# One 512-column matmul for h_hi and h_lo in the last four feed-forwards of a two-block float32 network

## What was changed

In feed-forwards 2 to 5 (the last four; stage number 3 and up), h_hi and h_lo lie side by side in one tile, and for each weight tile of the gate and up products w_hi meets both in one matmul of 512 columns, w_lo meets h_hi in one of 256 columns as before. The gate and up products get a PSUM bank each. w_hi*h_lo then stands in the second half of the bank. ScalarE copies that half to SBUF, VectorE adds the first half to it, and Silu and the multiplication read the sums. All other products read the same values through the views h_hi and h_lo.

```diff
-        h_hi = sb("h_hi", [P, KT, SEQ], F32R)
-        h_lo = sb("h_lo", [P, KT, SEQ], F32R)
+        h_both = sb("h_both", [P, KT, 2, SEQ], F32R)
+        h_hi, h_lo = h_both[:, :, 0, :], h_both[:, :, 1, :]
...
+        def paired_product(pe, out_bank, g0, i=0, norm=None):
+
+            slot = g0 % RING
+            pe.wait_ge(lo_ready, g0 + 1 + RING * i)
+            mm = None
+            for k in range(KT):
+                w = slice(k * P, (k + 1) * P)
+                if norm is not None:
+                    pe.wait_ge(h_lo_done, KT * norm + k + 1)
+                pe.matmul(out_bank[:, :], w_hi[:, slot, w],
+                          h_both[:, k, :, :].rearrange("p s t -> p (s t)"), start=k == 0, stop=False)
+                mm = pe.matmul(out_bank[:, 0:SEQ], w_lo[:, slot, w], h_hi[:, k, :], start=False,
+                               stop=k == KT - 1)
+            mm.then_inc(panel_used, 1)
...
+        PAIRED = 3
+        both = region(0, 2, 2, SEQ)
...
+        def pair_banks(f):
+
+            return (bank[4 + f % 2], bank[6 + f % 2]) if f else (bank[0], bank[1])
...
                 if s0 + f >= 2:
                     pe.wait_ge(hidden_done, s0 + f - 1 + 2 * i)
-                channel_product(pe, up_bank(f)[:, 0:SEQ], g, i,
-                                norm=STAGES.index(("ffn", n)) if f == 0 else None)
+                if at >= PAIRED:
+                    for j, out_bank in enumerate(pair_banks(f)):
+                        paired_product(pe, out_bank, g + j, i, norm=at if f + j == 0 else None)
+                    return
+                channel_product(pe, up_bank(f)[:, 0:SEQ], g, i, norm=at if f == 0 else None)
                 channel_product(pe, up_bank(f)[:, SEQ:2 * SEQ], g + 1, i)
...
-                act.wait_ge(panel_used, base + (3 * f + 1 if f else 2) + RING * i)
-                act.activation(ffn_buf[:, f % 2, :], up_bank(f)[:, 0:SEQ],
-                               ACT.Silu).then_inc(silu_done, 1)
+                if paired:
+                    if s0 + f >= 2:
+                        act.wait_ge(hidden_done, s0 + f - 1 + 2 * i)
+                    for j, b in enumerate(pair_banks(f)):
+                        act.wait_ge(panel_used, base + (3 * f + j if f else 1 + j) + RING * i)
+                        act.activation(both[:, f % 2, j, :], b[:, SEQ:2 * SEQ],
+                                       ACT.Copy).then_inc(second_half, 1)
+                    act.wait_ge(pair_added, 2 * (paired_before(n) + f + 2 * i) + 1)
+                    act.activation(ffn_buf[:, f % 2, :], both[:, f % 2, 0, :], ACT.Silu).then_inc(silu_done, 1)
+                else:
+                    act.wait_ge(panel_used, base + (3 * f + 1 if f else 2) + RING * i)
+                    act.activation(ffn_buf[:, f % 2, :], up_bank(f)[:, 0:SEQ],
+                                   ACT.Silu).then_inc(silu_done, 1)
...
+            def add_pair(f, i):
+
+                for j, b in enumerate(pair_banks(f)):
+                    dve.wait_ge(second_half, 2 * (paired_before(n) + f + 2 * i) + j + 1)
+                    dve.tensor_tensor(both[:, f % 2, j, :], b[:, 0:SEQ], both[:, f % 2, j, :],
+                                      ALU.add).then_inc(pair_added, 1)
+
             def hidden(f, i=0, between=None):
 
+                if paired:
+                    add_pair(f, i)
+                    dve.wait_ge(pair_added, 2 * (paired_before(n) + f + 2 * i) + 2)
                 dve.wait_ge(silu_done, s0 + f + 1 + 2 * i)
                 if s0 + f >= 2:
                     dve.wait_ge(f_lo_done, s0 + f - 1 + 2 * i)
-                dve.tensor_tensor(ffn_buf[:, 2 + f % 2, :], ffn_buf[:, f % 2, :],
-                                  up_bank(f)[:, SEQ:2 * SEQ], ALU.mult).then_inc(hidden_done, 1)
+                up = both[:, f % 2, 1, :] if paired else up_bank(f)[:, SEQ:2 * SEQ]
+                dve.tensor_tensor(ffn_buf[:, 2 + f % 2, :], ffn_buf[:, f % 2, :], up,
+                                  ALU.mult).then_inc(hidden_done, 1)
```

More of the change, by code:

```diff
@@ L327, in build_program, with paired_before @@
         f_lo_done = sem("f_lo_done")
+        PAIRED = 3
+        both = region(0, 2, 2, SEQ)
+        second_half = sem("second_half")
+        pair_added = sem("pair_added")
+        def paired_before(n):
+            return FT * sum(STAGES.index(("ffn", j)) >= PAIRED for j in range(n))
+        def pair_banks(f):
+            return (bank[4 + f % 2], bank[6 + f % 2]) if f else (bank[0], bank[1])
         def up_bank(f):
@@ L334, in ffn_pe @@
             base, s0 = FIRST[("ffn", n)], FT * n
+            at = STAGES.index(("ffn", n))
             def up(f, i=0):
@@ L372, in ffn_act @@
             base, s0 = FIRST[("ffn", n)], FT * n
+            paired = STAGES.index(("ffn", n)) >= PAIRED
             def hidden(f, i=0):
-                act.wait_ge(panel_used, base + (3 * f + 1 if f else 2) + RING * i)
-                act.activation(ffn_buf[:, f % 2, :], up_bank(f)[:, 0:SEQ],
-                               ACT.Silu).then_inc(silu_done, 1)
+                if paired:
[11 more added lines that the diff above has]
+                                   ACT.Silu).then_inc(silu_done, 1)
                 act.wait_ge(hidden_done, s0 + f + 1 + 2 * i)
@@ L1891, in mix3_act @@
                 act.wait_ge(attended_turned, b + 1)
-                act.activation(h_hi[:, 2 * b:2 * b + 2, :].rearrange("p k t -> p (k t)"),
-                               bank[4 + b][:, :], ACT.Copy).then_inc(m3_hi, 1)
+                act.activation(h_hi[:, 2 * b:2 * b + 2, :],
+                               bank[4 + b][:, :].rearrange("p (k t) -> p k t", k=2), ACT.Copy).then_inc(m3_hi, 1)
             act_panels(act, M3 + 16, 5)
@@ L1972, in mix3_dve @@
                 r = slice(2 * b, 2 * b + 2)
-                dve.tensor_tensor(h_lo[:, r, :].rearrange("p k t -> p (k t)"), bank[4 + b][:, :],
-                                  h_hi[:, r, :].bitcast(F32).rearrange("p k t -> p (k t)"),
+                dve.tensor_tensor(h_lo[:, r, :], bank[4 + b][:, :].rearrange("p (k t) -> p k t", k=2),
+                                  h_hi[:, r, :].bitcast(F32),
                                   ALU.subtract).then_inc(m3_lo, 1)
```

## The program it belongs to

```python
D_MODEL = 1024
SEQ = 256
D_FF = ((8 * D_MODEL // 3 + 127) // 128) * 128      # 2816

def swiglu(h, w_gate, w_up, w_down):
    return (jax.nn.silu(h @ w_gate) * (h @ w_up)) @ w_down
...
    for i in range(DEPTH_2):
        x = x + MACARON_WEIGHT * swiglu_2(rmsnorm(x, norm_g[i, 0]),
                                        ffn_w_gate[i, 0], ffn_w_up[i, 0], ffn_w_down[i, 0])
        h = rmsnorm(x, norm_g[i, 1])
        ...
        x = x + MACARON_WEIGHT * swiglu_2(rmsnorm(x, norm_g[i, 2]),
                                        ffn_w_gate[i, 1], ffn_w_up[i, 1], ffn_w_down[i, 1])
```

## The kernel as it stood

| | |
|---|---|
| time, median of 3 runs | 1715.95 us (1714.08 to 1716.29) |
| span of the profiled execution | 1713.4 us |
| mean granted TensorE clock | 0.959 |
| PE busy (matmuls) | 1581.6 us, 92%, x10288 |
| DVE busy | 1058.8 us, 62% |
| ACT busy | 716.8 us, 42% |
| POOL busy | 263.5 us, 15% |
| chain that ended last, PE's share | 66% |
| matmuls 128x256, channel products, each of three kinds | x2376, 285 to 288 ns each |
| matmuls 128x512, down products, each of three kinds | x528, 393 to 396 ns each |

### Profiler output for the unedited kernel

How to read it: one execution, slowest core, us unless ns; L and a number is a source line. 1 busy time by engine, 2 the same in 40 slices (tenths; PEclk the granted TensorE clock), 3 DMA queues, 4 the chain that set the end, 5 groups by cost and what they waited for, 6 DMA issues and landing times.

```text
span 1713.4 us, 28025 instructions
## 1 busy us (share of the span) xinstructions
PE 1581.6 (92%) x10288; PEld 1417.2 (83%) x10288; DVE 1058.8 (62%) x1344; ACT 716.8 (42%) x1145; POOL 263.5 (15%) x264
## 2 busy tenths in 40 slices
PE   4899869899789999899999999999999988999996
PEld 1599858775569999899988789998999987889995
DVE  7779994699566555555555755555555548655553
ACT  3344322432344444544444444444544436454442
POOL 1489951144310000100000000000000000000000
PEclk9799978898989999999999999999999999999998
DMA  6599755340036665655554335555555532245551
GB/s 219 217 335 335 256 190 197 128 135 25 25 111 216 217 217 183 239 184 184 184 160 148 111 124 183 186 186 174 172 184 184 184 123 99 74 148 184 184 184 50
DMA packets 80195, 292.79 MB, mean 171 GB/s; under 512 B 9019, under 2 KB 9372, under 8 KB 79564
## 3 DMA queue, kind: packets, MB, share of 16 engines
q1 hardware_dynamic: 74432, 270.71, 46.7%
q0 software_dynamic: 4784, 19.09, 3.1%
q10 hardware_dynamic: 924, 2.25, 0.4%
HBM read 288.87 MB, written 3.15 MB: 170 GB/s over the span
## 4 chain that ended last, share of the span: by engine, by line
PE 66%; DVE 3%; ACT 3%; POOL 1%; issue 1%; DMA 0%; DVEq 0%; ACTq 0%; POOLq 0%
PE bank L199 61%; PE bank L317 1%; PE bank L1488 1%; ACT arena L255 1%; DVE w_lo L183 1%; PE bank L1501 1%; ACT w_hi L177 0%; PE bank L1812 0%; PE bank L1790 0%; PE bank L1801 0%; ACT h_hi L275 0%; ACT arena L1884 0%; DVE arena L493 0%; POOL arena L1285 0%; ACT arena L1869 0%
## 5 line engine op out<-in xcount | busy, mean ns | idle before, releaser
L199 PE MATMUL bank<-h_hi,w_hi 128*128 128x256 f32 x2376 | 683.8, 288 | 20.7 <-DVE h_lo L308 7.1
L199 PE MATMUL bank<-h_lo,w_hi 128*128 128x256 f32 x2376 | 677.1, 285 | 0.0
L199 PE MATMUL bank<-h_hi,w_lo 128*128 128x256 f32 x2376 | 676.7, 285 | 0.0
L183 DVE TENSOR_TENSOR w_lo<-raw,w_hi 128x1024 fp32r<-128x1024 f32 x458 | 562.1, 1276 | 98.1 <-ACT w_hi L177 96.8
L199 PEld LDWEIGHTS bank<-h_hi,w_hi 128*128 128x128 f32 x2376 | 460.6, 194 | 35.0 <-DVE h_lo L308 9.3
L177 ACT ACTIVATE w_hi<-raw 128x1024 fp32r<-128x1024 f32 x458 | 453.8, 1049 | 31.9 <-PE bank L199 30.8
L199 PEld LDWEIGHTS bank<-h_lo,w_hi 128*128 128x128 f32 x2376 | 460.9, 194 | 5.7 <-issue 1.0
L199 PEld LDWEIGHTS bank<-h_hi,w_lo 128*128 128x128 f32 x2376 | 460.4, 194 | 0.0
L378 ACT ACTIVATE arena<-bank 128x256 f32<-128x256 f32 x132 | 50.5, 383 | 541.9 <-PE bank L199 541.9
L411 DVE TENSOR_TENSOR arena<-arena,bank 128x256 f32<-128x256 f32 x132 | 55.6, 421 | 343.1 <-ACT arena L378 343.1
L199 PE MATMUL bank<-w_hi,f_hi 128*128 128x512 f32 x528 | 209.2, 396 | 15.2 <-DVE f_lo L416 15.2
(11 more groups left out here) (285 smaller groups left out, 1315.1 us busy)
## 6 DMA issues: line engine op xcount, KB each, us to landing
raw<-panels SPq DMA_DIRECT2D x458, 512.0 KB, 4.5
arena<-ada SPq DMA_DIRECT2D x56, 512.0 KB, 4.9
arena<-ada POOLq DMA_DIRECT2D x16, 512.0 KB, 3.9
spectrum<-arena POOLq DMA_DIRECT2D x2, 1024.0 KB, 7.2
arena<-rows POOLq DMA_DIRECT2D x4, 512.0 KB, 4.1
arena<-spectrum POOLq DMA_DIRECT2D x1, 2048.0 KB, 13.9
X<-x_in SPq DMA_DIRECT2D x1, 1024.0 KB, 5.3
arena<-decay ACTq DMA_DIRECT2D x2, 512.0 KB, 6.6
```

Source lines behind the costliest of these rows:

```text
L183: dve.tensor_tensor(w_lo[:, slot, :], raw[:, slot, :], w_hi[:, slot, :].bitcast(F32), ALU.subtract).then_inc(lo_ready, 1)
L199: last = pe.matmul(out_ap, a, b, start=start and n == 0, stop=stop and n == 2)
```

## On the chip

The edit hardly moved the run time (-0.29%).

The changed kernel takes 1709.45 us (median of 8 runs, 1706.1 to 1713.72), the kernel before, timed beside it, 1715.51 us (8 runs, 1710.55 to 1717.48). The ratio is 0.9971 with a 95% interval of 0.9958 to 0.9985: faster by 5.0 us (2.6 to 7.2) where 16 us were forecast. The two medians alone differ by 6.1 us; a difference that is given with an interval is taken from the ratio. The time lies outside the predicted range.

A forecast was written before the change was run, and what follows sets the result against it. TensorE was taken to bound the kernel, so matmul spacing had to save: 16.5 us from pairs, less 0.2 at stage starts, gave 1715.95 - 16.3 = 1699.6 us. Predicted 1699.8 us, range 1697.5 to 1704.5.

The forecast's parts named there:

- The saving of a pair: Gate and up products of four feed-forwards: about 0.012 us back per weight tile, 1,408 pairs, 16.5 us in all.
- The added work: Four ScalarE and VectorE operations of 0.38 to 0.42 us per hidden tile lie beside TensorE, both engines under two thirds busy.
- the last hidden tile is ready before its down product: End of a stage: chain ends about 2.4 us after the pair's last matmul, inside the 2.74 us down product; no wait.
- The way to the other side: ScalarE and VectorE waits stall TensorE 0.25 us for each of 88 tiles: 22 us, kernel 1721.6 us; chance of slower 0.03.

## Review

### Why the prediction was wrong

The direction was right and the size was not: 16.3 us were forecast and 5.0 us (2.6 to 7.2) measured. Two terms failed: the wide matmuls in turns with narrow ones gave back 9.7 us and not 16.5, and the added copies and additions, put at nothing, cost 4.6 us.

**The saving of a pair was taken too large.** The prediction set one matmul of 512 columns at 0.228 us and one of 256 at 0.120 and had 0.0117 us come back from each of 1,408 weight tiles. Both spacings were read in runs of one width. In the changed kernel the widths take turns, and a pair takes 0.353 us, not 0.348: 0.0067 us come back, a tile goes from 8.50 to 8.39 us, and 88 tiles give 9.7 us instead of 16.5. Two kernels tie the loss to the turns. With the same matmuls sorted, eight wide ones and then eight narrow ones in each product, the spacings are 0.226 and 0.119 us and the tile 8.31 us. With all of them 512 wide and w_hi and w_lo still in turns they are 0.226 us apart. The turns are not the whole condition, though: before the first down product of one feed-forward of the changed kernel 23 pairs in a row, in turns like all others, took 0.347 us each. What inside TensorE costs these 5 to 7 ns a pair, and what spares them there, was not found out.

The kernel with the sorted matmuls was 13.9 us faster than the kernel before. That is no measure of the turns alone: of the 8.9 us between its profile and that of the change 3.3 lie in the four feed-forwards, 5.0 in transposes and a mixer that ran at the full clock for longer, and 0.5 ahead of the changed part.

The Trainium skill, in "TensorE: Matmul & The Clock Gate", section "Back-to-back issue gap", gives N/2.4 + 2.5 ns for an isolated matmul at the full clock: 109 and 216 ns, an estimate by that page, for 256 and 512 columns. The traces show 120 and 226 to 228 ns for these float32r streams, and the measurement decides.

**The added work was taken to cost nothing.** "What is added lies beside TensorE" holds for the tiles: with the additions and the three narrow matmuls as before, a tile takes 8.50 us as ever. Yet that kernel took 1719.26 us against 1714.64, ratio 1.0029 (1.0017 to 1.0042), 4.6 us more by the medians. The prediction checked that the last hidden tile is ready before its down product, which it is: in the last feed-forward its chain ends 2.4 us after the last up product, inside the down product ahead. It didn't ask what VectorE does next. At the ends of three feed-forwards the longer chain delays the low half of a panel for the next stage, so that VectorE is still busy with it when the down product's first result is ready; the updates of X start 1.34 us behind the start of the last down product instead of 0.88, and TensorE stands 1.93 us instead of 1.55 before the next norm. Moving that one subtraction behind the norm's diagonals, with every addition kept, brought the time back to that of the kernel before, ratio 0.9997 (0.9986 to 1.0008). So it is shown that the cost hangs on where this subtraction stands. The same move was not tried on the kernel before or on the changed one, so whether it would have gained time there too is open.

How three longer waits become 4.6 us is open. PE's waits for the diagonals grow from 7.7 to 8.9 us, 1.2 in all, and no more than that is in every profile with the longer wait. Behind a longer wait the norm's transposes took 5.47 us instead of 3.84, in part at 1.2 GHz, in two places: once in the changed kernel and once in the one with narrow matmuls and additions. Four profiles have the longer wait (the changed kernel, the narrow one with additions, the sorted one and the one all 512 wide), at 12 places; the four with 1.55 us show no low clock at the same 12. If two in twelve is how often it happens, three places cost 0.8 us more on average, an estimate from these counts, and 2.6 of the 4.6 us stay unexplained. The clock recorded for every run points to the clock for them, but not to the longer wait as what lowers it:

| kernel | longer wait | runs | mean granted clock |
|---|---|---|---|
| before | no | 15 and 17 | 0.962 and 0.961 |
| changed | yes | 8 | 0.958 |
| narrow, with additions | yes | 8 | 0.959 |
| the same, subtraction moved | no | 12 | 0.962 |
| wide, without additions | no | 8 | 0.959 |
| changed, sorted by width | yes | 4 | 0.9625 |

The clock is low without the longer wait in one kernel and high with it in another. A rival explanation therefore stands: that these edits shift later work in time, above all the third mixer's attention, and so change how much of it meets the lower clock. In the profiles this attention began at the lower clock in the changed kernel, in the narrow one with additions, in the one without additions, in the one all 512 wide and in one of the two of the kernel before; it did not in the other, in the sorted one and after the subtraction was moved.

**How far the parts add up.** 9.7 us from the tiles less 4.6 us for the added work is 5.1; measured are 5.0 by the ratio and 6.1 by the medians. So near an agreement is in part luck: with the wide matmul alone, no copies and additions, the kernel was 8.4 us faster (5.8 to 11.1) where the tiles give 9.7. The first profiles of the two kernels differ by 3.6 us of span: 9.7 from the tiles, less 1.2 for three longer waits, 1.6 for the slow transposes, 2.2 in the third mixer and 1.0 that the changed kernel was already behind where its changed part begins.

**The way to the other side** (ScalarE and VectorE hold up the hidden tile so that TensorE waits 0.25 us per tile) did not happen: in 1550 to 1660 us PE was busy all 110.00 us.

**One difference in the first two profiles is no sign of the change.** The third mixer took 117.96 us in the changed kernel, at a low clock when its attention began, and 115.78 in the kernel before; a second profile of the kernel before had 117.74. The same page of the Trainium skill, section "What's actually happening", says that the point at which the clock changes varies from run to run; in these two profiles of one kernel it fell in different places.

### What to carry to other kernels

Read a matmul's spacing where its neighbours are those that it will have: streams of one width were 0.226 and 0.120 us apart, and in turns a pair mostly cost 5 to 7 ns more. Sorting them by width brought the tile down by another 0.08 us; it took back up to 0.9 us at the beginning of each feed-forward, where the narrow matmuls no longer fill the waits for h_lo. When work is added to an engine off the critical path, follow its program order to the end of the stage: here the cost hung on one unrelated operation, pushed against a result that the path waits for. And of a change of a few microseconds read the mean clock of all runs beside the time, before one profile is taken as its account.

### Not expected of the hardware

- Matmuls of 512 and 256 columns in turns take 0.353 us a pair, in a pattern that repeats every three pairs (1.06 us), with the copies and additions beside them and without; sorted, 0.345 to 0.349 for one of each. But in the first two tiles of one feed-forward the same turns held 0.347 us for 23 pairs.
- The granted clock fell to the lower level in one execution and not in another of the same program at the same place, behind a wait of TensorE of 2.8 us in both: 3.78 us instead of 1.99 for the first eight matmuls of the attention.
